# Own tokens' high and low parts side by side, a two-column halo, and transposes one unit sooner

## The edit

The own tokens get a tile of their own, h_own: for each k tile 2 low and 2 high columns of the last two halo tokens, then 256 high and 256 low columns. The whole halo goes to h_halo. In feature_unit the high weights multiply 260 adjacent columns (low halo, high halo, own high), so the halo's low share lands in two PSUM columns of its own; the two shares are added later, by GpSimd for conv_c (add_halo_c) and by one more VectorE addition for conv_u. In wide_unit the 512 columns are now adjacent. Probabilities are transposed 6 units behind the scores and split at `now` 7, each one unit sooner; the second query block is transposed after unit Q + 7, not Q + 8.

```diff
-        h_both = sbuf("h_both", [P, 2, KT, HALO + T], F32R)
+        h_own = sbuf("h_own", [P, KT, 4 + 2 * T], F32R)
+        h_halo = sbuf("h_halo", [P, 2, KT, HALO], F32R)
...
+        LAST_LO, LAST_HI, OWN_HI, OWN_LO = slice(0, 2), slice(2, 4), slice(4, 4 + T), slice(4 + T, 4 + 2 * T)
+        h_hi, h_lo = h_own[:, :, OWN_HI], h_own[:, :, OWN_LO]
+        m_hi, m_lo = h_hi, h_lo
...
             def feature_unit(unit, use):
...
                 for kt in range(KT):
-                    for n, (w, moving) in enumerate(((lo, h_hi), (hi, h_lo), (hi, h_hi))):
-                        ins = nc.tensor.matmul(dst, w[:, kt, :], moving[:, kt, cols],
+                    row = h_own[:, kt, :]
+                    whole = (slice(0, 4 + T), hi, row[:, 0:4 + T])
+                    rest = ((slice(2, 4 + T), lo, row[:, 2:4 + T]), (slice(4, 4 + T), hi, row[:, OWN_LO]))
+                    for n, (cols, w, moving) in enumerate((*rest, whole) if kt else (whole, *rest)):
+                        ins = nc.tensor.matmul(bank(use)[:, cols], w[:, kt, :], moving,
...
             def wide_unit(unit, use):
...
-                    both = (bank(use).rearrange("p (a n) -> p a n", a=2), hi[:, kt, :], h_both[:, :, kt, own])
-                    small = (bank(use)[:, 0:T], lo[:, kt, :], h_hi[:, kt, own])
+                    both = (bank(use), hi[:, kt, :], h_own[:, kt, 4:4 + 2 * T])
+                    small = (bank(use)[:, 0:T], lo[:, kt, :], h_own[:, kt, OWN_HI])
...
             def attention(unit):
...
-                    if behind == 7:
+                    if behind == 6:
                         transpose_p(u)
...
-                if unit == Q + 6:
-                    transpose_q(0)
+                if unit in (Q + 6, Q + 7):
+                    transpose_q(unit - Q - 6)
...
-                if s in (0, 2):
-                    transpose_q(1 + s // 2)
+                if s == 2:
+                    transpose_q(2)
...
             def input_hi(n, half):
...
+                if t == 0:
+                    copy(h_own[:, tiles, LAST_HI], rows_ps(n)[:, tiles, P - 2:P])
...
             def conv_evacuate(unit):
...
-                    copy(conv_c[:, c % 2, :], bank(use)[:, 0:T + 2]).then_inc(bank_free[use % RING], 1)
+                    copy(halo_c[:, c % 2, :], bank(use)[:, 0:4])
+                    copy(conv_c[:, c % 2, 4:4 + T], bank(use)[:, 4:4 + T]).then_inc(bank_free[use % RING], 1)
...
-                if now in (Q + 7, Q + 9, Q + 11, Q + 13):
-                    q_hi((now - Q - 7) // 2)
+                if now in (Q + 7, Q + 8, Q + 11, Q + 13):
+                    q_hi((now - Q - 6) // 2)
...
-                    if behind == 8:
+                    if behind == 7:
                         probs_hi(u)
...
             def conv_step(unit):
...
-                    mult(conv_u[:, :], bank(use)[:, 0:T + 2], conv_c[:, c % 2, :]).then_inc(free, 1)
+                    dve.wait_ge(halo_c_ready, c + 1)
+                    mult(conv_u[:, :], bank(use)[:, 0:T + 4], conv_c[:, c % 2, :]).then_inc(free, 1)
                     dve.wait_ge(free, use // RING + 1)
-                    nc.vector.tensor_scalar(conv_y[:, :], conv_u[:, 0:T], taps[:, c, 0:1], None, ALU.mult)\
+                    nc.vector.tensor_add(conv_u[:, 2:4], conv_u[:, 2:4], conv_u[:, 0:2]).then_inc(halo_u_ready, 1)
+                    dve.wait_ge(halo_u_ready, c + 1)
+                    nc.vector.tensor_scalar(conv_y[:, :], conv_u[:, 2:2 + T], taps[:, c, 0:1], None, ALU.mult)\
...
-                if now in (Q + 7, Q + 9, Q + 11, Q + 13):
-                    q_lo((now - Q - 7) // 2)
+                if now in (Q + 7, Q + 8, Q + 11, Q + 13):
+                    q_lo((now - Q - 6) // 2)
                 for u in range(STEPS):
-                    if now - scores_after(u) == 8:
+                    if now - scores_after(u) == 7:
                         probs_lo(u)
...
+            def add_halo_c(c):
+
+                use = USE_CONV + 4 * c
+                pool.wait_ge(bank_free[use % RING], use // RING + 1)
+                low, high = (halo_c[:, c % 2, first:first + 2].unsqueeze(1).broadcast_to([P, 2, 2]) for first in (0, 2))
+                nc.gpsimd.tensor_tensor(conv_c[:, c % 2, 0:4].rearrange("p (a n) -> p a n", a=2), low, high, ALU.add)\
+                    .then_inc(halo_c_ready, 1)
...
-            join(0)
-            for u in range(STEPS):
-                if u + 1 < STEPS:
-                    join(u + 1)
+            for c in range(KT):
+                if c > 0:
+                    join(c - 1)
+                add_halo_c(c)
+                if c > 1:
+                    mask_mixed(c - 2)
+            join(STEPS - 1)
+            for u in range(STEPS - 2, STEPS):
                 mask_mixed(u)
```

More of the change, by code:

```diff
@@ L111, in build @@
         otmp = sbuf("otmp", [P, 2, P])
-        conv_c = sbuf("conv_c", [P, 2, T + 2])
-        conv_u = sbuf("conv_u", [P, T + 2])
+        conv_c = sbuf("conv_c", [P, 2, T + 4])
+        halo_c = sbuf("halo_c", [P, 2, 4])
+        conv_u = sbuf("conv_u", [P, T + 4])
         conv_y = sbuf("conv_y", [P, T])
@@ L152, in build, with h_parts @@
         q_rows = qu[:, :, :].rearrange("p h n -> p (h n)").rearrange("p (c h n) -> p c h n", h=HEADS, n=HR)
-        h_lo, h_hi = h_both[:, 0, :, :], h_both[:, 1, :, :]
-        m_hi, m_lo = h_hi[:, :, 0:T], h_lo[:, :, 0:T]
+        LAST_LO, LAST_HI, OWN_HI, OWN_LO = slice(0, 2), slice(2, 4), slice(4, 4 + T), slice(4 + T, 4 + 2 * T)
+        h_hi, h_lo = h_own[:, :, OWN_HI], h_own[:, :, OWN_LO]
+        m_hi, m_lo = h_hi, h_lo
+        def h_parts(t):
+            return [h_halo[:, part, :, :] if t == 0 else h[:, :, (t - 1) * P:t * P] for part, h in enumerate((h_lo, h_hi))]
         pt_hi_flat, pt_lo_flat = (a[:, :, :, :].rearrange("p a h n -> p (a h n)") for a in (pt_hi, pt_lo))
@@ L274, in build @@
         o_added = sem("o_added")
-        conv_c_ready = sem("conv_c_ready")
+        halo_c_ready = sem("halo_c_ready")
+        halo_u_ready = sem("halo_u_ready")
         tap_done = sem("tap_done")
@@ L304, in token_cols @@
             return slice(t * P, (t + 1) * P)
-        def own_cols(t):
-            return slice(HALO + t * P, HALO + (t + 1) * P)
         block = ctx.enter_context(nc.Block())
@@ L367, in wait_bank, with feature_unit @@
                     pe.wait_ge(bank_free[use % RING], use // RING)
-            def feature_unit(unit, dst, cols):
+            def feature_unit(unit, use):
                 wait_weights(unit)
@@ L383, in wide_unit @@
                 hi, lo = parts(unit, KT)
-                own = slice(HALO, HALO + T)
                 for kt in range(KT):
-                    both = (bank(use).rearrange("p (a n) -> p a n", a=2), hi[:, kt, :], h_both[:, :, kt, own])
-                    small = (bank(use)[:, 0:T], lo[:, kt, :], h_hi[:, kt, own])
+                    both = (bank(use), hi[:, kt, :], h_own[:, kt, 4:4 + 2 * T])
+                    small = (bank(use)[:, 0:T], lo[:, kt, :], h_own[:, kt, OWN_HI])
                     for n, (dst, w, moving) in enumerate((small, both) if kt else (both, small)):
@@ L440, in first_slab_high @@
                 for a in range(2):
-                    nc.tensor.matmul(bank(USE_GA[0] + t), h_hi[:, 2 * unit + a, own_cols(t)], hi[:, a, :],
+                    nc.tensor.matmul(bank(USE_GA[0] + t), h_hi[:, 2 * unit + a, token_cols(t)], hi[:, a, :],
                                      start=unit == 0 and a == 0, stop=False)
@@ L447, in first_slab_low_weights @@
                 for a in range(2):
-                    nc.tensor.matmul(bank(USE_GA[0] + t), h_hi[:, 2 * unit + a, own_cols(t)], lo[:, a, :],
+                    nc.tensor.matmul(bank(USE_GA[0] + t), h_hi[:, 2 * unit + a, token_cols(t)], lo[:, a, :],
                                      start=False, stop=False)
@@ L454, in first_slab_low_rows @@
                 for a in range(2):
-                    ins = nc.tensor.matmul(bank(USE_GA[0] + t), h_lo[:, 2 * unit + a, own_cols(t)], hi[:, a, :],
+                    ins = nc.tensor.matmul(bank(USE_GA[0] + t), h_lo[:, 2 * unit + a, token_cols(t)], hi[:, a, :],
                                            start=False, stop=False)
@@ L460, in kv_tile @@
             def kv_tile(n):
-                t = TILE_ORDER[n]
+                rows_lo, rows_hi = h_parts(TILE_ORDER[n])
                 dst = bank(USE_KV + n)[:, 0:2 * KVH * HD]
@@ L473, in kv_tile @@
                         kt = SLABS * (unit - KV) + a
-                        for m, (left, w) in enumerate(((h_lo, hi), (h_hi, lo), (h_hi, hi))):
-                            ins = nc.tensor.matmul(dst, left[:, kt, token_cols(t)], w[:, a, :],
+                        for m, (left, w) in enumerate(((rows_lo, hi), (rows_hi, lo), (rows_hi, hi))):
+                            ins = nc.tensor.matmul(dst, left[:, kt, :], w[:, a, :],
                                                    start=kt == 0 and m == 0, stop=kt == KT - 1 and m == 2)
@@ L589, in _ @@
                     wait_weights(s)
```

(32 more changed lines are left out.)

## The computation

```
h = rmsnorm(x, g_pre)
xc, bg, cg, zc, q, k, v, za, ga, gb = split(h @ w_in)
ua = silu(zc) * (bg * causal_conv3(cg * xc))            # width 3, per channel
ya = ua @ w_proj_conv
ub = silu(za) * sliding_window_attention(rope(q), rope(k), v, sinks)   # window 128, 16 heads of 64, 2 kv heads
yb = ub @ w_proj_attn
y  = (sigmoid(ga) * ya + sigmoid(gb) * yb) @ w_out
out = x + rmsnorm(y, g_post)
```

## Where the time went without the edit

| what | value |
|---|---|
| time, median of 3 (lowest to highest) | 302.59 us (302.54 to 303.6) |
| profiled execution, its own time | 304.54 us |
| its span, slowest core (all cores) | 302.5 us (298.7 to 302.5) |
| busy share PE / DVE / ACT / POOL | 95% / 79% / 58% / 11% |
| one step, 139.30 to 153.25 us: DVE / ACT / POOL busy | 13.14 / 9.38 / 3.22 of 13.95 us |
| PE's idle time before scores (L509) | 2.0 us, 6 times |
| PE's idle time before pt_mixed's matmuls (L538) | 1.5 us, longest 1.3 |
| PE's idle time before the query transposes (L493), until DVE's qu | 0.6 us, once |

### Its profile

How to read it: one execution, slowest core, us unless ns; L and a number is a source line. 1 busy time by engine, 2 the same in 40 slices (tenths; PEclk the granted TensorE clock), 3 DMA queues, 4 the chain that set the end, 5 groups by cost and what they waited for, 6 DMA issues and landing times.

```text
span 302.5 us, 4434 instructions; the slowest of 8 cores (298.7 to 302.5 us)
## 1 busy us (share of the span) xinstructions
PE 286.9 (95%) x1641; PEld 249.1 (82%) x1641; DVE 237.8 (79%) x413; ACT 174.5 (58%) x315; POOL 34.4 (11%) x46
## 2 busy tenths in 40 slices
PE   4899999999999999999999999998999999999992
PEld 2668988888999988989898988886888888888881
DVE  0498686999799799999999999999997548646615
ACT  1478536555975758494766767865785433533420
POOL 1000030000000231231413131303000000000001
PEclk9999999999999999999999999999999999999997
DMA  6988725483536344334544454343467664472003
GB/s 118 342 276 254 276 86 194 141 275 108 187 133 271 139 141 140 141 140 141 152 145 177 151 197 154 141 141 139 139 199 265 248 249 153 146 236 103 2 0 139
DMA packets 9108, 51.25 MB, mean 169 GB/s; under 512 B 1536, under 2 KB 2176, under 8 KB 3456
## 3 DMA queue, kind: packets, MB, share of 16 engines
q1 hardware_dynamic: 8944, 50.98, 49.7%
q10 hardware_dynamic: 144, 0.00, 0.0%
HBM read 49.93 MB, written 1.05 MB: 169 GB/s over the span
## 4 chain that ended last, share of the span: by engine, by line
PE 74%; DVE 15%; issue 3%; ACT 3%; DMA 2%; POOL 1%; DVEq 0%; POOLq 0%; ACTq 0%
PE ring_ps L398 27%; PE ring_ps L375 15%; PE ring_ps L389 13%; PE side_ps L398 7%; DVE w_lo L891 5%; PE ring_ps L475 3%; PE side_ps L509 2%; DMA gpre_cols<-g_pre 2%; DVE att L888 2%; DVE gates L1029 1%; PE side_ps L520 1%; DVE pt_mixed L891 1%; POOL pt_mixed L1245 1%; DVE qu L891 1%; DVE kk L891 1%
## 5 line engine op out<-in xcount | busy, mean ns | idle before, releaser
L662 ACT ACTIVATE w_hi<-w_raw 128x1024 fp32r<-128x1024 f32 x90 | 93.4, 1054 | 56.7 <-PE ring_ps L398 34.0
L891 DVE TENSOR_TENSOR w_lo<-w_raw,w_hi 128x1024 fp32r<-128x1024 f32 x90 | 110.7, 1243 | 15.7 <-ACT w_hi L662 14.9
L389 PE MATMUL ring_ps<-h_both,w_hi 128*128 128x512 f32 x192 | 69.7, 401 | 0.0
L398 PE MATMUL ring_ps<-w_hi,h_both 128*128 128x512 f32 x176 | 55.8, 392 | 0.0
L389 PE MATMUL ring_ps<-h_both,w_lo 128*128 128x256 f32 x192 | 49.8, 280 | 0.0
L375 PE MATMUL ring_ps<-h_both,w_hi 128*128 128x258 f32 x256 | 46.2, 282 | 0.0
L389 PEld LDWEIGHTS ring_ps<-h_both,w_hi 128*128 128x128 f32 x192 | 35.8, 188 | 6.6
L375 PEld LDWEIGHTS ring_ps<-h_both,w_hi 128*128 128x128 f32 x256 | 39.4, 188 | 0.1
L398 PEld LDWEIGHTS ring_ps<-w_hi,h_both 128*128 128x128 f32 x176 | 33.1, 188 | 6.8
L389 PEld LDWEIGHTS ring_ps<-h_both,w_lo 128*128 128x128 f32 x192 | 36.3, 189 | 1.2
L375 PE MATMUL ring_ps<-h_both,w_lo 128*128 128x258 f32 x128 | 36.1, 282 | 0.0
(11 more groups left out here) (137 smaller groups left out, 426.5 us busy)
## 6 DMA issues: line engine op xcount, KB each, us to landing
w_raw<-weights SPq DMA_DIRECT2D x44, 1024.0 KB, 4.9
x_rows<-x SPq DMA_DIRECT2D x2, 512.0 KB, 8.7
w_raw<-weights SPq DMA_DIRECT2D x2, 512.0 KB, 10.5
out<-zc SPq DMA_DIRECT2D x4, 256.0 KB, 2.1
zc<-x SPq DMA_DIRECT2D x1, 512.0 KB, 12.6
prob<-g_post SPq DMA_DIRECT2D x1, 512.0 KB, 6.2
mask<-masks SPq DMA_DIRECT2D x4, 96.0 KB, 4.6
rope<-tables SPq DMA_DIRECT2D x1, 192.0 KB, 5.7
```

The costliest lines, as they stand in the source:

```text
L389: ins = nc.tensor.matmul(dst, w, moving, start=kt == 0 and n == 0, stop=kt == KT - 1 and n == 1)
L398: ins = nc.tensor.matmul(dst, left[:, kt, cols], w[:, a, :], start=kt == 0 and n == 0, stop=kt == KT - 1 and n == 2)
L662: return nc.scalar.activation(dst, src, ACT.Copy)
L891: return nc.vector.tensor_tensor(dst, a, b, ALU.subtract)
```

## On the chip

Change in run time: +1.6%.

The changed kernel takes 307.91 us (307.52 to 308.67, 4 runs) against 303.09 us for the kernel before (302.54 to 303.6, the three runs of the table and one more): a ratio of 1.016, 95% interval 1.0132 to 1.0188. It is slower.

The account below looks back on a forecast made before the run. TensorE was taken to lose time in a loop through ScalarE and nearly full VectorE. 4.7 us taken away, some 2.7 kept by VectorE, 0.4 lost on queries: about 1.7 us gained, 300.9 us, range 298.4 to 302.9 us.

Parts of the forecast that it names:

- 4.7 taken away less 2.7 and 0.4: Waits removed from TensorE in the convolution and attention stage, less the part VectorE keeps and the loss on the queries, us.
- VectorE's round: Convolution and attention stage: VectorE, busy 13.14 of 13.95 us a step, keeps some 2.7 us of the gain.
- VectorE's own round: Strongest way to a loss: VectorE, at 14.15 us a step instead of 13.95, sets the whole stage; kernel 303.5 us.
- The loop: Convolution and attention stage: TensorE loses time waiting for transposed probabilities to pass ScalarE and VectorE; VectorE waits for ScalarE.
- the 3.2 us before the scores: Attention: score blocks wait and run slow, 0.54 us a step, six times; transposing one unit sooner removes it.
- the 1.5 us before pt_mixed's matmuls: TensorE's last value block waits 1.5 us for pt_mixed; transposing one unit sooner should remove it.
- The halo's addition: One small VectorE addition more for each of eight channel tiles: 0.2 us each, 1.6 us together.
- the second query transpose: Query transposes: the first q_lo ends at 60.83 us, 1.2 us after TensorE would reach the second transpose.
- the later wait of 0.6 us: Query transposes: a later wait of 0.6 us was to go, partly offsetting the 1.2 us.
- the 0.4 us counted as lost: Query transposes: net loss of 0.3 to 0.6 us, entered in the sum as 0.4 us.

## Review

### Why the prediction of 300.9 us was wrong

The forecast was a gain of 1.7 us (its terms, 4.7 taken away less 2.7 and 0.4, make 1.6); the kernel became 4.8 us slower (307.91 against 303.09 us).

**The main cause** is the meeting of GpSimd's mask with VectorE. Splitting the probabilities one turn sooner puts the mask beside VectorE's low weights and denominators. The four-element addition of the denominator then lasts 1.25 us instead of 0.16 and ends within 0.03 us of the mask, in seven of its eight places (all but the first); one attention step (four units) takes 14.55 us where it took 13.95. With the mask cut to an eighth of its columns, VectorE's program unchanged, the addition took 0.28 us, the step 13.59 us, the kernel 302.14 us. A second run agrees: with VectorE's low weights and denominators moved ahead of the split, all work done, the addition took 0.16 us, the step 13.80 us and the kernel 301.83 us, 0.4% faster than before; there a wait of 0.34 us for ScalarE was filled as well.

The Trainium skill, page "SBUF — State Buffer", section "SBUF: two separate sides", says that a VectorE instruction with two SBUF inputs and a GpSimd instruction that reads SBUF exclude each other for a whole instruction, whichever starts first. The traces agree: the two-input addition is held until the mask ends, and conv_u, with one input from PSUM, is not (0.43 us beside the mask, in the run with VectorE's order changed).

**Step that failed, first:** VectorE's round. The sum let VectorE keep 2.7 of the 4.7 us; TensorE's waits at the transposes alone were 5.4 us. "VectorE's own round", which the prediction named as its way to a loss (303.5 us), was sized at 14.15 us a step, as the old 13.95 plus 0.2 for the halo's addition, and measured 14.55. The loop was the right one: VectorE waits for ScalarE's copies, which wait for the exponentials (a wait of 0.34 us, forecast 0.4), and TensorE then waits for VectorE at the transpose. But VectorE's durations were carried over from the old order, as if they belonged to the operations alone. Part of them was time beside a neighbour: conv_y's first tap had 0.46 us of waiting for the mask in it and lost that, the denominator's addition gained 1.09 us. Together with the halo's addition of 0.16 us that is 0.79 us more, and 0.60 us of it showed in the step. The price was in the trace of before: conv_y's tap took 0.35 us in the first two channel tiles, without the mask, and 0.81 us beside it.

**Step that failed, second:** the layout was counted as equal columns and nothing else. In the slab units, where 128 columns of the activations are the stationary operand and 512 columns of weights move, a matmul became slower by 5 to 6 ns: 13.63 to 14.00 us for 60 of them, even with qu and ua (the tiles with the two branches' results) as stationary operand, whose shape did not change. They had moved by 128 bytes. The kernel before with a 128-byte unused tile in front of them, no instruction changed, slowed exactly these (0.680 to 0.697 us for three) and took 304.46 us against 303.43. The changed kernel with the own columns on multiples of 256 bytes, and qu and ua back on multiples of 512, had the old pace and took 305.7 us: about 2.2 us of the loss (2.5 us when each kernel is set against the kernel before measured beside it).

**How the two add up:** with the earlier split alone in the old layout the step was 14.36 us and the kernel 304.6 us, 1.0 us slower than before, so the move of the split was no gain even there. With the new layout and the old split it was 305.84 us, 2.3 us slower, and the step 13.91 us: the halo's addition went into VectorE's wait for ScalarE. With both, the step is 14.55 us instead of 14.36, as VectorE had become the slower engine and the halo's addition shows: over seven steps 1.3 us, an estimate from these two steps. The three make 4.6 of the 4.8 us.

**What held:** the 3.2 us before the scores and the 1.5 us before pt_mixed's matmuls went away, though behind the latter a new wait of 0.9 us for VectorE appeared. The halo's addition took 0.16 us, forecast 0.2.

**What was mis-sized without much effect:** the second query transpose waited 0.5 us, not 1.2, because VectorE's low part of the first query block ended at 60.12 us and not 60.83; the later wait of 0.6 us, before the third query block, went as forecast. TensorE reaches the last gate unit at 69.65 us, against 69.71 in the kernel before, so the 0.4 us counted as lost came to nothing.

A kernel with the new order on VectorE and the aligned rows together was not run, so what the two would give at once is open.

### What to carry to other kernels

When an operation on VectorE or GpSimd moves by one turn, list what will run beside it on the other of the two: an operation's old duration may include time held by a neighbour (0.46 of 0.81 us here), and a four-element addition may be the next to be held (1.25 us). Where an engine is near full, its own order decides what an earlier start upstream is worth. When a tile's size changes, look at where the tiles behind it now start: here stationary operands moved by 128 bytes cost 0.017 us for three matmuls, 1.0 us in the kernel.

### What was not expected of the hardware

- A four-element addition on VectorE lasted 1.25 us beside a GpSimd multiplication of 128x512. Two inputs in SBUF are not the only case: conv_y's tap, which reads one tensor from SBUF, lasted 0.81 us beside it and 0.35 without. GpSimd is held in turn: its mask lasts 2.3 us when it starts together with VectorE's low weights (1.22 us), but 1.30 us where no such operation runs when it starts, as at the end of the run with VectorE's order changed. There VectorE's next two-input multiplication was the one held, 1.05 us instead of 0.69 (timeline of VectorE, then GpSimd):

```profile
201.22 1.05 DVE L902 TENSOR_TENSOR gates<-gates 128x512 f32<-128x512 f32 x1
...
200.43 1.30 POOL L1271 TENSOR_TENSOR pt_mixed<-pt_mixed,in_front 128x512 fp32r<-128x512 f32 x1 [11.39 <-DVE pt_mixed L905]
```

- The 512-column matmuls run at 0.680 to 0.683 us for three with the stationary tile on a multiple of 256 or 512 bytes, and at 0.695 to 0.699 us with it 16 to 128 bytes past one, at the same granted clock (1.00, the 2.4 GHz level, from 261 to 276 us in the kernels before and after, in the one with the unused tile and in the one with aligned rows). The weight load's own record is 188 ns at either pace.
